# Two of four weight sums of a seven-product matmul made by adding DMAs, and four slots for modulation rows

## The edit

GpSimd now makes, for each seven-product tile, a pair of sums in a buffer of its own (two slots in the area of the cosine and sine tables): one DMA loads quarter a21 twice, a second one adds a11 and a22 to the copies. GpSimd issues both and waits for the first before the second. SyncE loads only three quarters of the tile. VectorE makes the other two sums from the pair; signs change in the operands that depend on them. ScalarE and VectorE split the pair and the other half separately. The modulation rows move to a buffer of four slots over the area that the seven products' operands use, and SyncE's order of loads changes.

```diff
@@ -505,6 +505,8 @@
             hid_tile = lambda n: self.con[:, at:at + S] if isinstance(n, int) and n == FT - 1 else \
                 hid[:, bass.ds(n, 1), :].rearrange("p a t -> p (a t)")
 
+            with nc.sbuf_tensor(self.tag + "mod_rows", [P, 4, D], F32) as mod_rows:
+                pass
             t_high, t_low = self.sb("t_high", [P, KD, S], F32R), self.sb("t_low", [P, KD, S], F32R)
             pure_h, pure_l = self.sb("pure_high", [P, 2, 3 * S], F32R), self.sb("pure_low", [P, 2, 3 * S], F32R)
             half = self.sb("half", [P, KD])
@@ -516,16 +518,18 @@
             TOK = [slice(0, S // 2), slice(S // 2, S)]
 
             rows = [parts_area[:, s, 0:4, S // 2:S] for s in range(2)]
+
+            at_ = CON["cos"][0]
+            pair_raw = self.con[:, at_:at_ + 4 * S].rearrange("p (s a n) -> p s a n", s=2, a=2)
             rounds = 0
             if beside:
 
-                at_ = CON["cos"][0]
-                wk = self.con[:, at_:at_ + 2 * Modulation.CHUNK].rearrange("p (s n) -> p s n", s=2)
-                rounds, mod = beside[1], self.second_mod(beside[0], wk)
+                rounds, mod = beside[1], self.second_mod(beside[0], mod_rows[:], slots=4)
             (gate_ps, silu_done, hid_done, t_base, t_made, t_split, t_ready, pure_high, pure_low, sums_made,
-             products, kept, rows_made, last_row, window_high, window_low, half_done, out_done, added) = self.sems(
+             pair_high, products, kept, rows_made, last_row, window_high, window_low, half_done, out_done, added) = self.sems(
                 "gate_products silu_done hidden_done t_base t_made t_high_done t_low_done pure_high_done pure_low_done sums_made "
-                "products kept rows_made last_row window_high window_low half_done out_done added")
+                "pair_high_done products kept rows_made last_row window_high window_low half_done out_done added")
+            pair_loaded, pair_summed = self.sems("pair_loaded0 pair_loaded1"), self.sems("pair_summed0 pair_summed1")
             fifth = [self.rstd[:, tok] for tok in TOK]
             sq = parts_area[:, 0]
             root = Root(self, next_g, next_scale, [sq[:, n, :] for n in range(KD)], ps[:, 0, :], added)
@@ -542,6 +546,8 @@
             one, six, five, seventh, three, four, two = range(7)
             half_bank = lambda s, i: ps[:, 6, TOK[s]] if i == two else ps[:, 3 * s + i // 2, TOK[i % 2]]
             both_halves = lambda s, i: ps[:, 3 * s + i // 2, :].rearrange("p (a t) -> p a t", a=2)
+
+            count = lambda r, s: 16 * (r + (1 - (PLAIN - s + 1) // 2))
 
             def wait_loaded(eng, r, s):
                 eng.wait_ge(w.loaded[w.slot(s)], 16 * (r + (w.base + s) // 2 + 1))
@@ -561,26 +567,34 @@
             with nc.Block() as block:
                 @block.sync
                 def _(sp):
+                    def piece(r, s):
+                        return w_gu[bass.ds(2 * r + s, 1)].rearrange("a p k n -> (a p) (k n)")
+
                     def up(r, s):
-                        w.load(sp, 2 * r + s, s, w_gu[bass.ds(2 * r + s, 1)].rearrange("a p k n -> (a p) (k n)"))
+                        n, src = 2 * r + s, piece(r, s)
+                        sp.wait_ge(w.low_done, n + (w.base - 1))
+                        sp.dma_start(w.raw[:, w.slot(s), 0:3 * S], src[:, 0:3 * S]).then_inc(w.loaded[w.slot(s)], 16)
 
                     def down(r, s):
                         w.load(sp, 2 * r + s + FT, s, w_dn[bass.ds(4 * r + 2 * s, 2)].rearrange("a p n -> p a n"))
-                    in_pairs(sp, FT, up, first=1)
+                    w.load(sp, 2, 2, piece(1, 0))
+                    up(1, 1)
+                    up(2, 0)
+                    up(2, 1)
+                    pair_by_pair(sp, up, 6, FT)
                     down(0, 0)
                     down(0, 1)
                     if beside:
                         def round_(g):
                             down(g + 1, 0)
-                            mod.load(sp, g, (2, 3, 4, 5))
                             down(g + 1, 1)
-                            mod.load(sp, g, (6, 7))
-                            mod.load(sp, g + 1, (0, 1))
-                        mod.load(sp, 0, (0, 1))
+                            mod.load(sp, g, (4, 5, 6, 7))
+                            mod.load(sp, g + 1, (0, 1, 2, 3))
+                        mod.load(sp, 0, (0, 1, 2, 3))
                         with sp.Fori(0, rounds - 1) as g:
                             round_(g)
                         down(rounds, 0)
-                        mod.load(sp, rounds - 1, (2, 3, 4, 5, 6, 7))
+                        mod.load(sp, rounds - 1, (4, 5, 6, 7))
                     else:
                         with sp.Fori(1, FT // 4) as r:
                             down(r, 0)
@@ -637,8 +651,8 @@
                         w.ready(pe, r, s)
                         pe.wait_ge(kept, 2 * m + 1)
                         product(out(six), sums, 0, t_, tok1, 4).then_inc(products, 1)
-                        product(out(seventh), sums, 3, t_, tok1, 0).then_inc(products, 1)
-                        product(out(five), sums, 2, t_, tok0, 0).then_inc(products, 1)
+                        product(out(seventh), sums, 2, t_, tok1, 0).then_inc(products, 1)
+                        product(out(five), sums, 3, t_, tok0, 0).then_inc(products, 1)
                         product(out(three), sums, 1, h, tok1, 4).then_inc(w.used, 1)
 
                     def down_piece(s, a, n, **flags):
@@ -722,9 +736,11 @@
 
                     def split_sums(r, s):
                         n = 2 * r + s
-                        act.wait_ge(sums_made, 4 * number(n) + 4)
+                        act.wait_ge(pair_summed[s], count(r, s))
                         act.wait_ge(w.used, n + (w.base - 1))
-                        a(w.high[:, w.slot(s)], w.raw[:, w.slot(s)], ACT.Copy).then_inc(w.high_done, 1)
+                        a(w.high[:, w.slot(s), 2 * S:4 * S], pair_raw[:, s].rearrange("p a n -> p (a n)"), ACT.Copy).then_inc(pair_high, 1)
+                        act.wait_ge(sums_made, 2 * number(n) + 2)
+                        a(w.high[:, w.slot(s), 0:2 * S], w.raw[:, w.slot(s), 0:2 * S], ACT.Copy).then_inc(w.high_done, 1)
                     of = lambda n: (n // 2, n % 2)
                     norm.scalar(act)
                     for n in range(KD):
@@ -811,9 +827,24 @@
                             nc.gpsimd.tensor_tensor(late_sum, late_sum, late_sq[n % 2], ALU.add).then_inc(late_added, 1)
                         else:
                             nc.gpsimd.tensor_copy(late_sum, late_sq[0]).then_inc(late_added, 1)
+                    def add_second(r, s):
+                        n = 2 * r + s
+                        first = w_gu[bass.ds(n, 1)].rearrange("a p k n -> (a p) (k n)")[:, 3 * S:4 * S]
+                        if not (isinstance(n, int) and n < PLAIN + 2):
+                            pool.wait_ge(w.low_done, n + (w.base - 1))
+                        nc.gpsimd.dma_start(pair_raw[:, s], first.unsqueeze(1).broadcast_to([P, 2, S])).then_inc(pair_loaded[s], 16)
+                        pool.wait_ge(pair_loaded[s], count(r, s))
+                        nc.gpsimd.dma_start(pair_raw[:, s], w_gu[bass.ds(2 * r + s, 1)].rearrange("a p k (q n) -> (a p) (k q n)", q=2)
+                                            .rearrange("p (b c n) -> p b c n", b=2, c=2)[:, :, 0], accum_op=ALU.add).then_inc(pair_summed[s], 16)
                     if late:
-                        for n in range(KD):
-                            late_sums(n)
+                        pair_by_pair(pool, add_second, PLAIN, LATE + 2)
+                        for n in range(LATE + 2, LATE + 6):
+                            add_second(n // 2, n % 2)
+                            late_sums(2 * (n - LATE - 2))
+                            late_sums(2 * (n - LATE - 2) + 1)
+                        pair_by_pair(pool, add_second, LATE + 6, FT)
+                    else:
+                        pair_by_pair(pool, add_second, PLAIN, FT)
                     window(0, 0)
                     window(0, 1)
                     with pool.Fori(1, FT // 4) as r:
@@ -828,7 +859,8 @@
                     def finish_plain(n):
                         dve.wait_ge(w.used, w.base + n + 1)
                         dve.wait_ge(silu_done, n + 1)
-                        v.tensor_tensor(hid_tile(n), hid_tile(n), ps[:, plain_banks[n][1], :], mult).then_inc(hid_done, 1)
+                        v.scalar_tensor_tensor(out=hid_tile(n), in0=hid_tile(n), scalar=-1.0, in1=ps[:, plain_banks[n][1], :], op0=mult, op1=mult)\
+                            .then_inc(hid_done, 1)
 
                     def split_pure(r, s):
                         m = number(2 * r + s)
@@ -838,13 +870,24 @@
                     def make_sums(r, s):
 
                         m = number(2 * r + s)
-                        a11, a12, a22, a21 = (w.raw[:, w.slot(s), i * S:(i + 1) * S] for i in range(4))
```

(38 more changed lines are left out.)

## What the kernel has to compute

```python
def swiglu_2(h, w_gu, w_down):
    gu = h @ w_gu                      # 512x1024 @ 1024x(2*2816)
    g, u = jnp.split(gu, 2, axis=-1)
    return (jax.nn.silu(g) * u) @ w_down

def second_block(x, c, w_mod, b_mod, ...):
    c_act = jax.nn.silu(c)
    for l in range(DEPTH_2):           # 2
        mod = (c_act @ w_mod[l] + b_mod[l]).reshape(c.shape[0], N_MOD, D_MODEL)
        h = modulate(x, g_norm[l, 0], mod[:, 0], mod[:, 1])
        x = x + 0.5 * mod[:, 2][:, None, :] * swiglu_2(h, w_ffn1_gu[l], w_ffn1_down[l])
        ...                            # the mixer
        h = modulate(x, g_norm[l, 2], mod[:, 6], mod[:, 7])
        x = x + 0.5 * mod[:, 8][:, None, :] * swiglu_2(h, w_ffn2_gu[l], w_ffn2_down[l])
    return rmsnorm_2(x, g_final)
```

## The kernel as it stood

| | before |
|---|---|
| time, median of 3 runs | 3084.52 us (3080.36 to 3085.5) |
| profiled execution, its own time | 3084.16 us |
| span in its trace | 3082.3 us |
| mean granted TensorE clock | 0.978 |
| TensorE (PE) busy | 2865.6 us, 93% |
| VectorE (DVE) busy | 2375.7 us, 77% |
| ScalarE (ACT) busy | 1440.6 us, 47% |
| GpSimd (POOL) busy | 344.7 us, 11% |
| DMA, software queue | 62.96 MB, 5.7% of 16 engines |
| DMA, hardware queue | 491.43 MB, 43.5% of 16 engines |

### Its profile

One profiled execution on the slowest core, in us unless ns is written; L12 is line 12 of the kernel. 1 busy time (PEld: TensorE's weight loads), 2 busy tenths in 40 slices (PEclk: granted clock), 3 DMA queues, 4 the chain that ended last, 5 costly groups with the idle time before them and its releaser, 6 DMA issues. The chain is left out here.

```text
span 3082.3 us, 46400 instructions
## 1 busy us (share of the span) xinstructions
PE 2865.6 (93%) x16536; PEld 2396.9 (78%) x16536; DVE 2375.7 (77%) x2913; ACT 1440.6 (47%) x1741; POOL 344.7 (11%) x393
## 2 busy tenths in 40 slices
PE   8999888999999999999989999998999989999998
PEld 4876557777777778897767799876998767789986
DVE  7757758999999978887758688877888666588843
ACT  4125437888888845442146433314333125454421
POOL 0100013333333310101100000010000100000000
PEclk9989999999999999999999999999999999999999
DMA  8552247999999992225631222374223752122221
GB/s 319 169 188 96 90 165 282 368 361 375 373 359 360 368 355 83 95 92 177 235 126 58 80 96 95 117 251 152 94 95 107 252 189 75 63 96 95 94 97 68
DMA packets 115857, 555.68 MB, mean 180 GB/s; under 512 B 20656, under 2 KB 22192, under 8 KB 73776
## 3 DMA queue, kind: packets, MB, share of 16 engines
q1 hardware_dynamic: 89264, 491.43, 43.5%
q0 software_dynamic: 26496, 62.96, 5.7%
HBM read 549.10 MB, written 37.75 MB: 190 GB/s over the span
## 5 line engine op out<-in xcount | busy, mean ns | idle before, releaser
L178 DVE TENSOR_TENSOR stream_low<-stream_raw,stream_high 128x2048 fp32r<-128x2048 f32 x156 | 357.4, 2291 | 254.1 <-ACT stream_high L173 156.0
L173 ACT ACTIVATE stream_high<-stream_raw 128x2048 fp32r<-128x2048 f32 x75 | 143.4, 1913 | 452.7 <-DMA stream_raw<-in_ffn_dn 264.2
L727 ACT ACTIVATE stream_high<-stream_raw 128x2048 fp32r<-128x2048 f32 x76 | 145.5, 1914 | 372.2 <-DVE stream_raw L847 372.2
L473 PE MATMUL ffn_ps_psum<-ffn_t_high,stream_high 128*128 128x256 f32 x912 | 266.8, 293 | 54.6 <-ACT area_f L710 54.6
L473 PE MATMUL ffn_ps_psum<-ffn_pure_high,stream_high 128*128 128x512 f32 x704 | 285.4, 405 | 23.9 <-DVE ffn_pure_low L892 21.5
L317 DVE TENSOR_TENSOR expert_low<-expert_raw,expert_high 128x2048 fp32r<-128x2048 f32 x128 | 292.9, 2289 | 6.3 <-ACT expert_high L313 3.2
L474 PE MATMUL ffn_ps_psum<-ffn_pure_low,stream_high 128*128 128x512 f32 x704 | 278.5, 396 | 0.0
L475 PE MATMUL ffn_ps_psum<-ffn_pure_high,stream_low 128*128 128x512 f32 x704 | 278.1, 395 | 0.0
L475 PE MATMUL ffn_ps_psum<-ffn_t_high,stream_low 128*128 128x256 f32 x912 | 260.9, 286 | 0.0
L474 PE MATMUL ffn_ps_psum<-ffn_t_low,stream_high 128*128 128x256 f32 x912 | 260.8, 286 | 0.0
L313 ACT ACTIVATE expert_high<-expert_raw 128x2048 fp32r<-128x2048 f32 x128 | 244.6, 1912 | 20.4 <-PE experts_g_psum L475 20.4
(11 more groups left out here) (540 smaller groups left out, 7633.8 us busy)
## 6 DMA issues: line engine op xcount, KB each, us to landing
expert_raw<-in_exp_gu SPq DMA_DIRECT2D x128, 1024.0 KB, 9.1
stream_raw<-in_ffn_gu SPq DMA_DIRECT2D x88, 1024.0 KB, 4.8
expert_raw<-in_exp_dn SPq DMA_DIRECT2D x64, 1024.0 KB, 10.7
con<-in_w_mod SPq DMA_DIRECT2D x120, 512.0 KB, 4.3
stream_raw<-in_ffn_dn SPq DMA_DIRECT2D x44, 1024.0 KB, 6.5
mix_mod_rows<-in_w_ada POOLq DMA_DIRECT2D x32, 512.0 KB, 4.4
stream_raw<-in_w_in SPq DMA_DIRECT2D x16, 1024.0 KB, 6.0
pieces_raw<-in_w_in SPq DMA_DIRECT2D x11, 1024.0 KB, 6.3
```

What stands on the lines that cost most here:

```text
L173: self.nc.scalar.activation(self.high[:, q], self.raw[:, q], ACT.Copy).then_inc(self.high_done, 1)
L178: self.nc.vector.tensor_tensor(self.low[:, q], self.raw[:, q], self.high[:, q].bitcast(F32), ALU.subtract)\
L473: mm(out, w[0], x[0], start=start, stop=False)
L727: a(w.high[:, w.slot(s)], w.raw[:, w.slot(s)], ACT.Copy).then_inc(w.high_done, 1)
```

## Measured

New time over old: 0.9529, so faster.

The changed kernel takes 2935.24 us (median of four runs, 2934.96 to 2949.94) against 3085.01 us, a ratio of 0.9529 (95% interval 0.9498 to 0.956): 150 us less, below the forecast range. Its profiled span is 2933.4 us with a mean granted clock of 0.991.

What follows compares the result with a forecast made beforehand. VectorE's ring was taken to bound the gate-and-up tiles, with TensorE taking over at 10.1 us. From 3084.5 us, 76 for the tiles and 15 for the down products came off: 2993 us, range 2970 to 3050.

Steps and rivals of the forecast that it cites:

- VectorE's ring: Gate-and-up tiles: VectorE's 9.9 us of work plus 1.2 us of waiting sets 11.1 us a tile; the change makes it 8.6.
- The tile, 76 us forecast: 76 seven-product gate-and-up tiles: each falls from 11.1 us to TensorE's 10.1 us, 1.0 us less per tile, 76 us in all.
- TensorE's short wait for the kept first product: Gate-and-up tiles: TensorE misses 1.0 us a tile waiting for a copy that is late because VectorE is late.
- the removed sums and the hidden wait: Gate-and-up tiles: two sums leave VectorE, 1.4 of 2.87 us, and splitting the pair early hides most of 1.2 us waiting.
- The modulation rows, 15 us forecast: Down products: four slots and weight loads issued ahead of rows give back about 15 of 21.5 us in TensorE's waits.
- The adding DMAs: Gate-and-up tiles: two successive 512 KB loads per pair take 9 to 11 us, the adding one dearer, and fit.
- a room of 14: Gate-and-up tiles: time from a slot's low part to its next sums, 15 us, 14 at the new pace; 3 to spare.
- the strongest case against: Gate-and-up tiles: slow adding DMA or issue puts pairs over 14 us, setting the tile; 11.6 us gives 3110; slower 0.11.

## Review

### Why the prediction was right in its direction and wrong in its size

The forecast was 2993 us, 91 us less, range 2970 to 3050. Measured were 2935 us, 150 us less.

**Main cause of the outcome.** Two independent parts of about 70 us each. In the seven-product tiles VectorE's ring, the work and waiting from one tile's sums to the next one's (11.1 us), ran longer than TensorE's matmuls (10.1 us), and the change brought it below them: with the adding DMAs and the divided split, but two slots and the old order of row loads, the kernel took 3016.7 us, a ratio of 0.9769, and the four up stages (gate-and-up products) went from 842.4 to 767.7 us. In three of the four layers the modulation rows came through two slots; VectorE fell behind on them and held up the down products and the end of the layer, and SyncE, held up in issuing them, also sent late for the next stage's first weights. With four slots and the new order of loads alone the kernel took 3020.0 us, a ratio of 0.978.

**The tile, 76 us forecast: right in size.** The four up stages gave 71.4 us. The reasoning was that TensorE's short wait for the kept first product is really VectorE being late, that VectorE's ring is 9.9 us of work and 1.2 us of waiting for ScalarE, and that TensorE's 84 matmuls at 0.12 us set the floor at 10.1 us. After the change TensorE is busy for 192.3 of 193 us in the second layer's up stage, and one turn of VectorE's ring, forecast at 8.6 us, took 8.7 (1321.79 to 1330.45, with 0.18 us of waiting).

**What did it there: more was credited to the DMAs than they did.** The forecast took the removed sums and the hidden wait together, 9.9 + 1.2 down to 8.6 us. But the floor is TensorE's, 1.0 us below the old ring, and hiding 1.2 us alone clears it. With four sums left on VectorE, no adding DMA, and only the split made in halves, the stages took 769.0 us, as good as the whole change's 771.0. With that split, the four slots and the new order of loads, the kernel ran at a ratio of 0.9534 beside the whole change's 0.9529. With the whole change, but VectorE again made to wait for ScalarE's high part, so that only the removed sums were left to help, the stages kept 56.8 us of the 71.4; TensorE's waits in that run stand behind late pairs (9.2 us) and behind additions of GpSimd's that ran beside VectorE (4.2 us). So hiding the wait gives all of the gain, taking the sums off gives most of it, and the two don't add.

**The modulation rows, 15 us forecast: the failed step.** The step said that TensorE loses 21.5 us in 12 waits for VectorE's window (the low part of the hidden values that a pair of down products needs), and that the slots give back about 15. They gave 37.0 us in the down stages and 34.6 us at the ends, 71.6 in all. Two terms were missing.

First, the end of the layer. The same view of waits had TensorE waiting 33.1 us in 7 times, up to 10.5 us at once, for VectorE's pairing of squares, in a row between the two that the forecast used; after the change that wait is 4.3 us. The forecast put it at nothing, without a reason. In the first layer TensorE's last matmul before the 10.5 us wait started at 1546.22, and the wait ended at 1557.12. VectorE's last modulation row ran until 1548.4:

```profile
1547.15 1.23 DVE L131 SCALAR_TENSOR_TENSOR con<-con,c_row 128x1024 f32<-128x1024 f32 x1 [1.90 <-DMA con<-in_w_mod]
...
1551.99 2.29 DVE L178 TENSOR_TENSOR stream_low<-stream_raw,stream_high 128x2048 fp32r<-128x2048 f32 x1 [3.12 <-ACT stream_high L173]
```

But the row is not what ended last. Before the pairing VectorE makes the low part of the next stage's first weight tile, and it waited 3.12 us more for ScalarE's high part of that tile. ScalarE had waited 16.06 us for the tile's load, and SyncE had issued that load only at 1542.09, after 13.53 us spent on the last six row loads:

```profile
1528.52 13.53 SPq L120 DMA_DIRECT2D con<-in_w_mod  x6
1542.09 0.91 SPq L166 DMA_DIRECT2D stream_raw<-in_w_in  x2
```

```profile
1550.05 1.91 ACT L173 ACTIVATE stream_high<-stream_raw 128x2048 fp32r<-128x2048 f32 x1 [16.06 <-DMA stream_raw<-in_w_in]
```

The other two layers show the same, with 2.95 and 2.72 us of VectorE's waiting in that place. So an estimated 3 us of each long wait are the late load, and the rest is VectorE's lag on the rows, which both come from the two slots. After the change the last four row loads take SyncE 3.77 us, the last row is done at 1496.2, 7 us before TensorE comes to the squares, and ScalarE's wait for that tile is ended by TensorE and no longer by the load.

Second, the down stages gave 37.0 us where 15 were forecast and 21.5 us of waits were counted. In the same view 2 more waits, 2.4 us, are for another form of the window's low part. A further part is clock: the granted clock over the three down stages was 0.95, 0.99 and 0.99 before and 1.00 after, an estimated 9 us (the shortfall times the stages' 131, 126 and 125 us). In the kernel before, after a wait of 3.27 us that ended at 1503.71, it is 0.50 (busy us and instructions of PE, PEld, DVE, ACT and POOL, then clock, DMA share, GB/s):

```profile
1503.00:1508.00 5.00, 4.29 (x10) 3.42 (x11) 2.94 (x5) 0.07 (x1) 0.00 (x0) 0.50 0.75 278
```

0.50 is 1.2 GHz in place of 2.4. After, a window of 110 us of down products (1393 to 1503) reads 1.00 and 110.00 us busy. The Trainium skill (TensorE: Matmul & The Clock Gate, "Part 1: The HAM clock gate") says that this clock follows how busy the engine has been; the trace agrees, with 0.50 behind this wait and 1.00 where there is none.

**The adding DMAs: dearer than forecast, and hidden all the same.** The forecast gave the two loads 9 to 11 us in a room of 14, from the end of a slot's low part to that slot's next sums. From the first load's issue to the landing of the second they took a median of 14.1 us over the 76 pairs (11.3 to 17.9), more than 14 us in 43 of them; one pair, issued at 1318.50, was used at 1332.90. The adding load was not the dearer one: it landed a median of 5.9 us after its issue, the copying one 7.0. VectorE waited 57.9 us for pairs in 21 tiles. It costs TensorE next to nothing, 1.2 us of waits for the kept product in the whole run, since VectorE's ring now has that slack. So the strongest case against, pairs that take over 14 us and set the tile, had its condition met in more than half of the tiles; the tile did not follow, and stayed at TensorE's pace. The room was larger as well, a median of 15.7 us, since with the split divided the low part ends 4.5 us after the sums begin and not 7.1.

```profile
DVE stream_raw L876 <- DMA con<-in_ffn_gu: 57.9, 21, 4.3
```

**The slots, and not the order alone.** The forecast named both the slots and the weight loads issued ahead of the rows. The changed kernel with two slots and the new order took 3031.1 us, and VectorE waited 125.5 us for rows; with two slots and the old order 3016.7 us and 106.9 us. So with two slots the new order costs time. With four slots and the new order no wait for these rows is left; four slots in the old order were not run. In the kernel before it was the second-largest of VectorE's waits:

```profile
DVE con L131 <- DMA con<-in_w_mod: 108.1, 58, 4.2
```

### What to carry to other kernels

When an engine's ring stands a little above the floor of the next one, the gain is the distance to that floor and no more; look for the cheapest thing that clears it. Here splitting one 2048-wide step into two halves, so that ScalarE's half hides behind VectorE's, does what 76 pairs of extra DMAs do. And when a side job makes an engine late, price every wait of the bottleneck engine that ends in it, the end of the stage among them. Look also at what stands behind the side job's loads in the queue that issues them: here it was the next stage's first weights, which kept VectorE waiting another 3 us at each of three layer ends.

### What the runs showed of the hardware

- A 512 KB load issued by GpSimd landed 4.4 us after issue in the kernel before and 6.2 us (median of both kinds) in the new pairs, beside SyncE's loads. From the first load's issue to the second's, which waits for it, the median was 7.6 us. The Trainium skill (DMA: Bandwidth & Descriptors, "Anatomy of one DMA — SWDGE (gpsimd) path") fits such a transfer at 2.0 us plus its bytes over 436 GB/s, an estimated 3.2 us here; in this kernel the measurement is about twice that, and it decides.
- Of the new pairs' loads, which each write 512 KB, the adding ones landed a median of 5.9 us after issue and the ones that copy a quarter twice 7.0 us. The issue itself held GpSimd for 1.09 us where the DMA adds and 0.73 us where it copies one quarter twice.
- Rows of VectorE that make a low part of 128x1024 took 1.22 us, but 2.31 and 2.37 us in the first layer beside two additions of GpSimd's on 128x512 (from 1281.08 to 1284.98, in the changed kernel with the pair's split held back). In the changed kernel itself two such rows took 2.92 and 2.19 us. Each of these rows lies beside a row of GpSimd's; a few others lie beside one and took 1.22 us.
- A wait of TensorE of only 1.9 us could cost clock behind it: after the one that ended at 1307.78, the granted clock from 1308 to 1312 was 0.57. Not every one did: the second layer's up stage had 15 such waits, up to 1.8 us long, and a granted clock of 0.99 all the same.

```profile
1308.00:1312.00 4.00, 4.00 (x23) 4.00 (x23) 3.90 (x6) 0.00 (x0) 0.00 (x0) 0.57 0.43 180
```
